# Joining two FFN stages: the first down product starts from a two-slot ring in buffers of the last up step

## The edit

The two functions become one block, `ffn`. The down stage's buffers lie over those of the up stage, except that the eleven steps of P1 use what the last up step leaves free: the loaded-weight buffer `raw` becomes a ring of two token-and-weight slots, and the even halves of `b_hi` and `b_lo` become rings of two split slots. The first two steps of P1 are loaded and split while the last up step still runs; its last VectorE operations are interleaved with the splits of steps 2 and 3. P1's half rows of weights go to the small ring instead of `fd_w`, so `fd_w` is loaded whole, a row at a time, from the end of the last up product on. From S on, the rings of four and three are as before. The PSUM banks of both stages are views of the same two quads.

```diff
-def ffn_up(nc, hi, lo, turned, w_up, conv_w, conv_b, act_t):
+def ffn(nc, hi, lo, h_held, turned, w_up, conv_w, conv_b, act_t, w_down, x1_dram, out):
...
+    RAWS, RING, EARLY = 4, 3, 2
+    AHEAD = 5
...
+    ORDER = (("P1", HF), ("S", NF), ("P5", HF), ("P6", HF), ("P2", HF), ("P7", HF), ("P3", HF), ("P4", HF))
...
+        up_held = ExitStack()
...
+        s_lo = sb("ff_slo", [P, TP, KC, P], F32R, "right")
+        s_hi = sb("ff_shi", [P, 2, HALF, PW], F32R)
+        t_hi = sb("ff_thi", [P, KC, 2, P], F32R)
+        t_lo = sb("ff_tlo", [P, KC, 2, P], F32R)
+        b_hi = sb("ff_bhi", [P, 2, KC, 2, P], F32R)
+        b_lo = sb("ff_blo", [P, 2, KC, 2, P], F32R)
+        raw = sb("ff_raw", [P, KC, 2, P])
...
+        up_held.close()
+        h_held.close()
+        wd = b.sb("fd_w", [P, NF, D])
+        c_lo = b.sb("fd_lo", [P, RING, 3 * PW], F32R)
...
+        c_hi, d_raw = (ctx.enter_context(nc.sbuf_tensor(n, shape, dt, side="right")) for n, shape, dt in (
+            ("fd_hi", [P, RING, 3 * PW], F32R), ("fd_raw", [P, RAWS, 2, PW], FP32)))
+        x_quad = b.ps("fd_xps", [P, 4, PW])
+        y_quad = b.ps("fd_yps", [P, 4, PW])
+        x_ps, y_ps, w_ps, v_ps = (x_quad[:, i] for i in range(4))
+        up, z_ps = y_quad[:, 0:3].rearrange("p a n -> p (a n)"), y_quad[:, 3]
+        early_hi, early_lo = (t[:, 0].rearrange("p k g n -> p (k g n)").rearrange("p (s n) -> p s n", s=EARLY)
+                              for t in (b_hi, b_lo))
+        early_raw = raw.rearrange("p k g n -> p (k g n)").rearrange("p (s j n) -> p s j n", s=EARLY, j=2)
...
+        def raw_of(n):
+            return early_raw[:, n % EARLY] if n < HF else d_raw[:, (n - HF) % RAWS]
+
+        def split_of(part, n):
+            if n < HF:
+                return (early_hi, early_lo)[part][:, n % EARLY]
+            return (c_hi, c_lo)[part][:, (n - HF) % RING]
...
+            if name == "P1":
+                got.append((dst[:, 1], w_down[k * P:(k + 1) * P, 0:PW]))
+            return got
...
+        def multiplied_after(n):
+
+            if n == last_step[steps[n][0]]:
+                return done[steps[n][0]], 4
+            return multiplied, n + 1 - sum(e < n for e in last_step.values())
+
+        def slot_freed(n):
+
+            return multiplied_after(n - (EARLY if n < HF else RING))
...
+            def load(n):
+                if n < EARLY:
+                    sp.wait_ge(t_split, NF)
+                elif n < HF:
+                    sp.wait_ge(lo_done, n - EARLY + 1)
+                elif n >= HF + RAWS:
+                    sp.wait_ge(lo_done, n - RAWS + 1)
+                for dst, src in loads(n):
+                    sp.dma_start(dst, src).then_inc(early_loaded[n % EARLY] if n < HF else loaded[(n - HF) % RAWS], 16)
+
+            def load_weights(k):
+                sp.dma_start(wd[:, k, :], w_down[k * P:(k + 1) * P, :]).then_inc(w_loaded[k], 16)
...
+            load_up(1)
+            for i in range(NF - 1):
                 if i + 2 < NF:
-                    load(i + 2)
-                store(i)
+                    load_up(i + 2)
+                store_act(i)
+            for n in range(4):
+                load(n)
+            sp.wait_ge(product["P3"], NF)
+            for n in range(4, HF):
+                load(n)
+                if n == 4:
+                    store_act(NF - 1)
+                if n % 2:
+                    load_weights((n - 5) // 2)
+            for k in range((HF - 4) // 2, AHEAD):
+                load_weights(k)
             sp.wait_ge(stored, 16 * NF)
+            for n in range(HF, N):
+                load(n)
+                if n - HF + AHEAD < NF:
+                    load_weights(n - HF + AHEAD)
+                if n == HF:
+                    load_x1("P2")
+                    load_x1("S")
+                for name, e in last_step.items():
+                    if n == e + 8 and name in sources:
+                        store(name)
+                    if n == e + 9:
+                        if name == "P1":
+                            load_x1("P7")
+                        if name == "S":
+                            load_x1("P3")
+                        if name == "P6":
+                            load_x1("P4")
...
+            def high(n):
+                act.wait_ge(*loaded_after(n))
+                if steps[n][0] == "S":
+                    act.wait_ge(w_loaded[steps[n][1]], 16)
+                if additions_until(n):
+                    act.wait_ge(added, additions_until(n))
+                if n < EARLY:
+                    act.wait_ge(product["P3"], NF - 1)
+                    act.wait_ge(product["SU"], NF - 1)
+                elif n < HF or n >= HF + RING:
+                    act.wait_ge(*slot_freed(n))
+                else:
+                    act.wait_ge(product["P3"], NF)
+                for dst, src in zip(split_places(0, n), operands(n)):
+                    a.activation(dst, src, ACT.Copy).then_inc(hi_done, 1)
...
                 copy_u2(i)
                 if i + 1 < NF:
                     weights_high(i + 1)
+                else:
+                    for n in range(EARLY):
+                        high(n)
                 copy_sample_gate(i)
                 copy_u3(i)
                 if i + 1 < NF:
                     weight_sums_high(i + 1)
...
+            for n in range(EARLY, N):
+                high(n)
+                if n == last_step["P5"] + 2:
+                    keep_p5()
...
                     weights_low(i + 1)
                     weight_sums(i + 1)
+                else:
+                    for n in range(EARLY):
+                        low(n)
                 gate_b(i)
...
-            finish(NF - 1)
+            up_a(NF - 1)
+            conv_up(NF - 1, 0)
+            conv_up(NF - 1, 1)
+            low(EARLY)
+            conv_up(NF - 1, 2)
+            low(EARLY + 1)
+            multiply(NF - 1)
+            for n in range(EARLY + 2, N):
+                if n + 1 < N:
+                    add(n + 1)
+                low(n)
+                for name, e in last_step.items():
+                    if n == e + 2 and name != "P5":
+                        take(name)
+                    if n == e + 4 and name == "P6":
+                        residual(p5, "P7", p5_x1, "P6")
+                    if n == e + 6 and name == "P6":
+                        residual(u2p5, "P3", u2p5_x1, "P6")
+            take("P4")
...
+                    if n == 0:
+                        pe.wait_ge((copied["U3"], block_done["GA"], block_done["GB"], copied["SU"])[t], NF)
...
-        ffn_up(nc, hi, lo, turned, w_up, conv_w, conv_b, act_t)
-    ffn_down(nc, act_t, w_down, x1_dram, out)
...
+    ffn(nc, hi, lo, h_held, turned, w_up, conv_w, conv_b, act_t, w_down, x1_dram, out)
...
```

More of the change, by code:

```diff
@@ L2188, in ffn_up @@
     A_COLS, B_COLS, S_COLS = slice(1, 1 + PW), slice(1 + PW, 1 + 2 * PW), slice(GAP + 1, GAP + 1 + DEC)
+    HF = NF // 2
+    RAWS, RING, EARLY = 4, 3, 2
+    AHEAD = 5
+    SAMPLE_COLS = slice(SEQ + 1, SEQ + 1 + DEC)
+    ORDER = (("P1", HF), ("S", NF), ("P5", HF), ("P6", HF), ("P2", HF), ("P7", HF), ("P3", HF), ("P4", HF))
     with ExitStack() as ctx:
         b = Bufs(nc, ctx)
[L2191 to L2192 removed]
@@ L2193, in ffn_up @@
[L2193 to L2203, removed]
@@ L2204, in ffn_up, with sb @@
-        u2_sb = b.sb("ff_u2", [P, PW])
-        u3_sb = p1_sb
-        up = b.ps("ff_up", [P, 3 * PW])
-        x_ps, y_ps, w_ps, z_ps, v_ps = (b.ps(f"ff_{n}ps", [P, PW]) for n in "xywzv")
+        up_held = ExitStack()
+        def sb(name, shape, dt=FP32, side="left"):
+            tensor = up_held.enter_context(nc.sbuf_tensor(name, shape, dt, side=side))
+            return tensor[tuple(slice(None) for _ in shape)]
+        hi, lo = hi[:, :, :], lo[:, :, :]
+        s_lo = sb("ff_slo", [P, TP, KC, P], F32R, "right")
@@ new lines, in ffn @@
+        s_hi = sb("ff_shi", [P, 2, HALF, PW], F32R)
[4 more added lines that the diff above has]
+        raw = sb("ff_raw", [P, KC, 2, P])
+        taps = sb("ff_taps", [P, 2 * NF, 3])
+        bias = sb("ff_bias", [P, 2 * NF])
+        pad_g = sb("ff_padg", [P, PAD])
+        pad_u = sb("ff_padu", [P, PAD])
+        gate = sb("ff_gate", [P, PAD])
@@ new lines, in ffn @@
+        p1_sb = sb("ff_p1", [P, PW])
+        u2_sb = sb("ff_u2", [P, PW])
+        u3_sb = p1_sb
+        up_held.close()
+        h_held.close()
+        wd = b.sb("fd_w", [P, NF, D])
+        c_lo = b.sb("fd_lo", [P, RING, 3 * PW], F32R)
+        sums = b.sb("fd_sums", [P, HF, PW])
+        p5 = b.sb("fd_p5", [P, 4, PW])
+        u2p5 = b.sb("fd_u2p5", [P, 4, PW])
+        p1x = b.sb("fd_p1x", [P, 4, PW])
+        x1b = b.sb("fd_x1", [P, 2, 4, PW])
+        c_hi, d_raw = (ctx.enter_context(nc.sbuf_tensor(n, shape, dt, side="right")) for n, shape, dt in (
+            ("fd_hi", [P, RING, 3 * PW], F32R), ("fd_raw", [P, RAWS, 2, PW], FP32)))
@@ L2217, in ffn_up @@
         gated, acted, stored = b.sem("ff_gated"), b.sem("ff_acted"), b.sem("ff_stored")
```

(321 more changed lines are left out.)

4 lines of the change are left out of this document (2 added, 2 removed).

## What the kernel has to compute

```python
x = x + mix @ w_out
u = dwconv_centred(rms_norm(x, norm2_w) @ w_ffn_up, ffn_conv_w, ffn_conv_b)   # width 3
gate, up = u[..., :D_FF], u[..., D_FF:]
return x + (jax.nn.silu(gate) * up) @ w_ffn_down
```

## Where the time went without the edit

| | before |
|---|---|
| median of 3 runs | 2094.2 us (2090.61 to 2095.07) |
| the profiled execution: time, span of its profile | 2086.44 us, 2084.3 us |
| PE busy | 1939.7 us (93%) |
| DVE busy | 1411.2 us (68%) |
| ACT busy | 726.9 us (35%) |
| first and last matmul of the down stage start | 1806.9 us, 2078.4 us |

### One profiled run, no edit

The page is one execution under the profiler, slowest core; times in us unless marked ns, Lnnn a source line. Parts: engine busy times, 40 slices in busy tenths (PEclk is TensorE's granted clock), DMA queues, the critical chain, the costliest instruction groups (busy, mean ns, idle before and its releaser), DMA issues. The chain is left out here.

```text
span 2084.3 us, 28247 instructions
## 1 busy us (share of the span) xinstructions
PE 1939.7 (93%) x10246; PEld 1657.4 (80%) x10246; DVE 1411.2 (68%) x1981; ACT 726.9 (35%) x1378; POOL 226.2 (11%) x242
## 2 busy tenths in 40 slices
PE   4899999999787999978999969999999999699998
PEld 3787888878676899966888857888888888588887
DVE  6664678545675788865322578877887777468976
ACT  5111122121575666743001333222333222244443
POOL 2000286430233110000000000000000000000000
PEclk7999999999876999999999979999999999899999
DMA  5423323323455111134411222222222221467463
GB/s 164 130 79 94 117 92 116 103 73 123 155 173 177 32 51 59 66 139 157 151 56 58 98 63 66 66 66 66 66 66 67 73 78 47 164 206 224 120 190 101
DMA packets 138536, 218.40 MB, mean 105 GB/s; under 512 B 11537, under 2 KB 73777, under 8 KB 137137
## 3 DMA queue, kind: packets, MB, share of 16 engines
q1 hardware_dynamic: 109168, 173.40, 26.1%
q10 hardware_dynamic: 29248, 43.41, 6.0%
HBM read 159.53 MB, written 57.24 MB: 104 GB/s over the span
## 5 line engine op out<-in xcount | busy, mean ns | idle before, releaser
L656 PE MATMUL pj_bank<-pj_whi,act_hi 128*128 128x512 f32 x400 | 160.1, 400 | 0.0
L656 PE MATMUL pj_bank<-pj_whi,act_lo 128*128 128x512 f32 x400 | 156.6, 392 | 0.0
L656 PE MATMUL pj_bank<-pj_wlo,act_hi 128*128 128x512 f32 x400 | 156.5, 391 | 0.0
L1090 ACT ACTIVATE at_pr<-at_sm,at_nm 128x385 f32<-128x385 f32 (+1 forms) x160 | 91.8, 574 | 70.7 <-DVE at_nm L1160 54.5
L1225 PEld LDWEIGHTS at_ops<-at_v,at_pt 128*128 128x128 f32 x832 | 111.4, 191 | 2.4 <-DVE at_pt L1143 1.9
L1225 PE MATMUL at_ops<-at_v,at_pt 128*128 128x64 f32 (+1 forms) x832 | 110.7, 265 | 1.0 <-DVE at_pt L1143 0.9
L1160 DVE CUSTOM_DVE_ANT_0 at_sm<-at_sps,at_mask,at_nsink 128x384 f32<-128x384 f32 (+1 forms) x160 | 89.9, 563 | 27.6 <-PE at_sps L1241 13.4
L2525 PE MATMUL ff_vps<-h_hi,ff_blo 128*128 128x256 f32 x352 | 99.4, 282 | 0.0
L2525 PE MATMUL ff_vps<-h_lo,ff_bhi 128*128 128x256 f32 x352 | 99.3, 282 | 0.0
L2525 PE MATMUL ff_vps<-h_hi,ff_bhi 128*128 128x256 f32 x352 | 99.3, 282 | 0.0
L2792 ACT ACTIVATE fd_hi<-fd_raw 128x512 fp32r<-128x512 f32 (+1 forms) x77 | 44.0, 571 | 128.9 <-PE fd_yps L2885 55.8
(11 more groups left out here) (350 smaller groups left out, 5544.3 us busy)
## 6 DMA issues: line engine op xcount, KB each, us to landing
fd_raw<-scratch_act SPq DMA_DIRECT2D x99, 256.0 KB, 2.8
ff_raw<-w_up SPq DMA_DIRECT2D x44, 512.0 KB, 4.7
pj_raw<-w_in SPq DMA_DIRECT2D x28, 512.0 KB, 3.8
scratch_act<-ff_gate SPq DMA_DIRECT2D x22, 640.5 KB, 3.3
sf_rows<-scratch_acs_rows SPq DMA_DIRECT2D x10, 1024.0 KB, 7.7
wo_raw<-w_out SPq DMA_DIRECT2D x16, 512.0 KB, 3.6
scratch_proj<-hd_pieces ACTq DMA_DIRECT2D x30, 256.0 KB, 2.1
n_x<-tokens SPq DMA_DIRECT2D x14, 512.0 KB, 4.3
```

Source lines behind the costliest of these rows:

```text
L656: m = nc.tensor.matmul(out, left(a, k), right(c, k), start=(k == 0 and i == 0), stop=(k == KC - 1 and i == 2))
L1090: nc.scalar.activation(pr[:, h % 4, 0:w], sm[:, h, 0:w], ACT.Exp, bias=nm[:, s, h:h + 1], scale=-1.0, accum_out=rowsum[:, s, h:h + 1]).the ...
```

## Measured

Run time stayed within half a per cent, up by 0.22%.

The changed kernel takes 2095.43 us in the median of 20 runs, the kernel before 2090.73 in 20 runs beside them: a ratio of 1.0022, interval 1.0012 to 1.0032, so it is slower by 4.7 us. 9 us of gain had been forecast. Ratios stand here as on record and are not the quotients of the two medians, but every interval holds that quotient too.

A forecast was written before the change was run, and what follows sets the result against it. TensorE was taken to bound the kernel on both sides of the join; 18 us of idle time and slow clock removed there, less 9 us of returning waits, gave 9 us gained, 2085 us, range 2079 to 2091.

The forecast's parts named there:

- gap and slow clock: At the join before P1: 16.2 us of idle time and about 2 us of slow clock can go, 18 in all.
- 9 given back: Waits expected to return: 3 us at the two-slot refill, 3 at step 5, 3 at the start of S.
- the sum: Whole kernel: 18 us gained at the join less 9 us of returning waits, 9 us gained, 2085 us.
- the start of S: S's second load stands behind 2 MB of residual tokens and whole weight rows on its queue: 3 us of waits.
- The two-slot ring: In P1, a raw slot is refilled only after its split, about 6 us for two steps of 5.5: 3 us.
- the load behind the last store: P1's step 5: load queued behind the last up store, hence behind VectorE's last multiplication: 3 us of waits.
- The way named as the strongest against a gain: P1's nine later steps at load speed, 4.5 us instead of 2.9: 14 us back, with 4 at S 2094 us.

## Review

### Why the prediction was wrong

The forecast was 2085 us, a gain of 9 (18 us of gap and slow clock gained, 9 given back); measured was a loss of 4.7, ratio 1.0022. The gap closed as forecast. What turned the gain into a loss is that some 23.5 us came back instead of 9: 9.9 of them from two things for which the sum had no term, slower matmuls and a longer end, and 4.5 from the start of S, which was sized too small.

- **The gap.** "16.2 us of idle time and about 2 us of slow clock can go" was right: P1's first matmul starts 0.23 us after the last up matmul instead of 16.60, and its first step takes 2.75 us instead of 4.77, 18.4 us in all.
- **The two-slot ring and the load behind the last store**, estimated at 3 + 3 us, gave back 6.1: P1's first ten steps took 33.3 us, where ten at 2.72 us take 27.2. The sum came out by luck, since the split did not: 5.0 of it are step 5, counted from 0 (3.2 us of wait, and a step that ran mostly at half clock behind it), whose load left 0.4 us after the 640 KB store and whose split began at 1812.7 us, 5.2 us after the issue; the ring's other waits cost about 1.
- **The start of S**, estimated at 3 us, gave back 7.5: 1.6 in P1's last step, which ends when S can start, and 5.9 in S's first two. The mechanism was right, the size off by more than half: 128 KB of tokens queued behind 2 MB of residual tokens and whole weight rows landed 10 us after their issue, TensorE waited 3.9 us for them, and the clock behind the wait cost the next step 1.6 us more (4.42 us instead of 2.78). Asking for the residual tokens three steps later made S 4.9 us shorter.
- **The step that failed: the sum took every other matmul to run as before.** It had no term for where the joined block puts its buffers, and none for its end. By the allocations the high ring came to lie 32 bytes off a multiple of 64, and twelve matmuls took 2.78 us instead of 2.72 at the same full clock. Over the 86 steps behind S's first two that is 5.3 us. With an unused tile of 1888 bytes ahead of the ring and nothing else changed, the steps were 2.72 us and the time that of the kernel before (ratio 0.9998); with a 32-byte shift alone in the kernel before, the steps were 2.78 us and the time rose by 0.29%.
- **The end, also without a term.** One block holds 89 semaphores where the second block held 29, and GpSimd clears them behind all else: that took 6.6 us instead of 2.0, and from the last matmul's start to the end 10.5 instead of 5.9. With 60 of them cleared during the matmuls the end took 6.2 us, and the time was about that of the kernel before (ratio 0.9997).

By the traces 18.4 us less 6.1, 7.5, 5.3 and 4.6 are a loss of 5.1, near the 4.7 measured. The two terms that were not in the sum are by themselves as large as the whole gain forecast. With the ring's address, the clearing and the residual loads all mended the kernel took 2079.97 us for 2088.95, ratio 0.9951 (0.9938 to 0.9965). By its trace that is the 16.4 us of the gap less 4.9 in P1, 1.2 in S and 0.5 at the end, 9.8 us; that it comes near the 9 us forecast is chance, since the forecast was for the kernel without these three edits. The way named as the strongest against a gain, the ring running at the speed of its loads with 14 us given back, did not happen.

What stays open is how the matmuls come to depend on where the high ring lies, and whether its own address or its distance from the low ring counts; the runs show only that they do.

### What to carry to other kernels

When buffers are laid out anew, check the byte at which each matmul operand begins: here a ring of fp32r operands off a 128-byte multiple cost 2 to 3% of the matmuls that read it, 0.3% of the kernel, and an unused tile of 96 bytes gave it back. A sum of gains and waits should have a line for it. When two blocks become one, count what happens only at a block's end (here the semaphores to be cleared) and do it while an engine is idle. On a shared queue, issue large transfers that are needed late behind the small ones that are needed next, and read a queue by the bytes that stand ahead of a load.

### What the runs showed of the hardware

- Where a ring of fp32r operands lies in SBUF changes the speed of matmuls: a step of twelve took 2.72 us with the ring on a multiple of 128 bytes by the allocations (two offsets to 2 KB), 2.78 us at 32 bytes off a multiple of 64, and 2.80 us on a multiple of 64 that is none of 128. The ring holds the stationary operand (the one that is loaded first) and the moving one alike, and no run moved one without the other, or put both rings equally far off a multiple of 128. The Trainium skill asks in "SBUF — State Buffer", section "Operand start alignment", only that an operand begin at a multiple of its element size, and says that this is about legality and not speed; all kernels here keep to it, and their speeds differ.
- Clearing 89 semaphores one by one on GpSimd took 6.6 us at the end of the changed kernel and 29 took 2.0 before, 70 to 74 ns for each, though each is listed at 44 ns.
- After waits of 3.2 and 3.9 us the granted clock averaged 0.70 and 0.57 over the next 5.6 and 4 us, and single matmuls were listed at 632 ns instead of 389: both holes were followed by a stretch at 1.2 GHz instead of 2.4. Behind the shorter waits, of 0.7 and 1.3 us, it stayed at 1.00.
